# Third weight unit ahead of constants and x by token, second unit by row block, more warm-up, gate-and-up between the residual turns

## The chip, the cores and the metric

The kernel runs on the eight cores of one Trainium2 chip, each a copy of the same program on its own 64 tokens. There is no exchange between cores: keys and values of all 512 tokens are computed on every core. The metric is the device time of the slowest core, in microseconds (us), lower is better. In the text TensorE, ScalarE, VectorE and SP (SyncE, which issues all transfers) are the engines; in the rows PE is TensorE's matmuls, PEld its weight loads, ACT ScalarE, DVE VectorE, SPq SP's issues.

## The reference

One decoder layer on x (512 x 1024, float32), cut to its core:

```python
h = rms_norm(x, attn_norm)
mq, mk, mv, dq, dk, dv = split(h @ w_in)            # 6 parts of 512 columns
mq, mk, dq, dk = rms_norm per head of 64, then rotary positions
moba_out = causal attention in blocks of 256        # 8 heads; with 2 blocks every past block is chosen
diff_out = (softmax(q0 k0) - lam * softmax(q1 k1)) v  # 4 heads of 128, then rms_norm, * 0.2
x = x + concat(moba_out, diff_out) @ w_out
h = rms_norm(x, ffn_norm)
x = x + (silu(h @ w_gate) * (h @ w_up)) @ w_down    # hidden width 2816
```

## The kernel before

**Weights.** All weights come from one array `wt` of 49 units, each 128 x 2048 float32 (1 MB), loaded in order of use by SP (`load`, L277 to L294). Units 0 and 1 are the two halves of the differential keys' matrix (rows 0 to 511 and 512 to 1023 of the model dimension, each as four row blocks of 128 x 512), 2 and 3 those of the MoBA keys, 4 to 7 queries, 8, 9, 10 and 13 values, 11, 12, 14 and 15 the output projection. From 16 on there are 11 groups of the feed-forward: two gate-and-up units (the halves of the model dimension) and one down unit each. A unit lies in one of ten slots or in the place of a tensor that is no longer used; `load` waits until that place is free and SP issues strictly in order.

**Keys and values** are computed in a split form: a weight unit w is divided into a high part (`w_hi`, ScalarE, L326, two slots) and a low part (`w_lo`, VectorE, L541, w minus the high part). x by dimension, times the norm's gain, is divided in the same way, into `h_hi` and `h_lo` by row block k of 8 (L334, L549). `token_rows` (L762) then makes three matmuls of 128 x 512 for a block of 128 tokens and a row block: high by high, low by high, high by low. A unit is 48 such matmuls. Unit 0 is loaded and split by row block (L275, L338, L556), in turn with the first four blocks of x. Unit 1 is loaded whole and split whole (`split_hi(1)`, `split_lo(1)`) and TensorE works it by token block (`kv_unit`, L779).

**The order at the start.** TensorE runs `WARM` = 10 matmuls on zeros (L828), then units 0, 1, 2, 3, then the query units 4 to 7 (L850), which need `own_x_by_dim` times the gain (VectorE, L644, semaphore `hq_s`), then values and attention. SP's queue holds gains, the eight x blocks with the four parts of unit 0 between, unit 1, the constants (0.8 MB), x by token (four parts of 0.5 MB), units 2 and 3, own x by dimension, unit 4, own x, unit 5 and on. ScalarE squares x by token for the row norms (L345), VectorE makes their reciprocal root (L577, `rx_s`), and ScalarE needs it as a scale when it takes a key bank out of PSUM (`k_evacuate`, L349). After that root come ScalarE's split of unit 2, evictions and squares of the four token blocks, and the split of unit 3 behind the fourth eviction (L391 to L403). VectorE has in order: low part of unit 2, `k_rows(0, 0)` (a reduction and three rotary steps), own x by dimension, `k_rows(0, 1)`, `k_rows(0, 2)`, low part of unit 3, `k_rows(0, 3)`, `k_norm(0)` (L641 to L650). `k_norm(0)` waits for the square of own x as well (L399, `own_ss`).

**The order at the end of attention.** The output projection's two halves of 512 columns go to two banks. VectorE adds x and both halves of the bank's rows (L707, L712), TensorE turns a half of the residual (`turn_x2`, L972), VectorE multiplies by the gain into `h2_by_dim` (L717). Half n is what gate-and-up unit n needs. TensorE makes both turns, then `gate_up(0, 0)` and `gate_up(0, 1)`. A unit of gate-and-up is eight matmuls of 512 columns in the trace. The order of the feed-forward is the list `FFN_STEPS`; its last entry is the down unit 48. After it VectorE adds and SP stores.

Of the kernel before, what the change touches and what calls it, by code (L numbers as in the profile page):

```python
# [16 lines left out]
ALU = mybir.AluOpType  # L17
# [89 lines left out]
WARM = 10  # L107
# [10 lines left out]
def build(nc, xT, xtok, xoT, xo, wt, vec, const, out):  # L118
    with ExitStack() as ctx:
# [102 lines left out]
        first_in = [sem(f"first_unit_in{k}") for k in range(4)]  # L222
# [7 lines left out]
        f_hi, f_lo = sem("first_unit_hi"), sem("first_unit_lo")  # L230
# [22 lines left out]
        def raw_wait(engine, u):  # L253

            slot, before, _ = RAW_OF[u]
            engine.wait_ge(raw_in[slot], 16 * (before + (slot != RAW_OF[0][0])))
# [10 lines left out]
        @block.sync  # L267
        def _(sp):

            sp.dma_start(VEC[:], vec).then_inc(vec_in, 16)  # L270
            for k in range(KT):
                sp.dma_start(XT[:, k], xT[:, k]).then_inc(x_in[k], 16)  # L272
                if k < 4:
                    cs = slice(k * COLS, (k + 1) * COLS)
                    sp.dma_start(RAW[RAW_OF[0][0]][:, cs], wt[0][:, cs]).then_inc(first_in[k], 16)  # L275

            def load(u):  # L277
                slot, _, before = RAW_OF[u]
                if before is not None:
                    sp.wait_ge(w_used, before + 1)  # L280
                elif slot == "kn":
                    sp.wait_ge(kt_s, DIFFS)
                elif slot == "sq":
                    sp.wait_ge(kn_s, 2 * TT)
                elif slot == "kt1":
                    sp.wait_ge(sc_s, PAIRS)
                elif slot in ("h0", "h2"):
                    sp.wait_ge(w_used, V_UNITS[1][0] + 1)
                elif slot in ("h1", "h3", "hi0", "hi1"):
                    sp.wait_ge(w_used, V_UNITS[1][1] + 1)  # L290
                elif slot in ("v0", "v1", "kt0"):
                    sp.wait_ge(pv_s, 1)
                    sp.wait_ge(po_s, 1)
                sp.dma_start(RAW[slot][:], wt[u]).then_inc(raw_in[slot], 16)  # L294

            load(1)
            sp.dma_start(CONST[:], const).then_inc(const_in, 16)
            for tt in range(TT):
                sp.dma_start(XTOK[:, tt], xtok[:, tt]).then_inc(xtok_in[tt], 16)  # L299
            load(2)  # L300
            load(3)
            sp.dma_start(XOT[:], xoT).then_inc(xot_in, 16)
            load(4)
            sp.dma_start(XO[:], xo).then_inc(xo_in, 16)
            for u in range(5, UNITS):
                load(u)
            for half in range(2):
                cs = slice(half * COLS, (half + 1) * COLS)
                sp.wait_ge(y_add, half + 1)
                sp.dma_start(out[:, cs], X2[:, cs]).then_inc(stored, 16)  # L310
            sp.wait_ge(stored, 32)
# [6 lines left out]
        def _(act):  # L318
# [13 lines left out]
            for k in range(KT):  # L332
                act.wait_ge(x_in[k], 16)
                nc.scalar.activation(HH[:, k], XT[:, k], ACT.Copy, scale=VEC[:, k:k + 1]).then_inc(hh_s, 1)  # L334
                if k < 4:
                    act.wait_ge(first_in[k], 16)
                    cs = slice(k * COLS, (k + 1) * COLS)
                    nc.scalar.activation(WHI[0][:, cs], RAW[RAW_OF[0][0]][:, cs],  # L338
                                         ACT.Copy).then_inc(f_hi, 1)
            split_hi(1)  # L340
# [51 lines left out]
            split_hi(2)  # L392
# [5 lines left out]
            act.wait_ge(xo_in, 16)  # L398
            nc.scalar.activation(junk, XO[:], ACT.Square, scale=D ** -0.5, accum_out=OWN_MS).then_inc(own_ss, 1)  # L399
# [3 lines left out]
            k_square(0, 3)  # L403
            act.wait_ge(lam_dot, 2)
# [102 lines left out]
        def _(dve):  # L507
# [30 lines left out]
            def split_lo(u):  # L538
                dve.wait_ge(w_hi, SPLIT_NO[u])
# [7 lines left out]
            for k in range(KT):  # L547
# [4 lines left out]
                if k < 4:  # L552
                    dve.wait_ge(f_hi, k + 1)
                    cs = slice(k * COLS, (k + 1) * COLS)
                    raw = RAW_OF[0][0]
                    nc.vector.tensor_tensor(WLO[raw][:, cs], RAW[raw][:, cs], WHI[0][:, cs].bitcast(F32),  # L556
                                            ALU.subtract).then_inc(f_lo, 1)
            split_lo(1)
# [19 lines left out]
            split_lo(2)  # L578
# [46 lines left out]
            def turner(p):  # L625
# [11 lines left out]
                else:  # L637
# [5 lines left out]
            dve.wait_ge(xot_in, 16)  # L643
            nc.vector.tensor_tensor(XOT[:], XOT[:], VEC[:, 0:KT].unsqueeze(2).broadcast_to([P, KT, OWN]),  # L644
                                    ALU.mult).then_inc(hq_s, 1)
# [3 lines left out]
            k_rows(0, 3)  # L649
            k_norm(0)  # L650
# [105 lines left out]
        def _(pe):  # L756
# [18 lines left out]
            def ready(u):  # L775
                pe.wait_ge(w_hi, SPLIT_NO[u])
                pe.wait_ge(w_lo, SPLIT_NO[u])
# [53 lines left out]
            for k in range(4):  # L831
# [4 lines left out]
                for tt in range(TT):  # L836
                    ins = token_rows(tt, tt, k, parts(0, k), k == 0, False)
            ins.then_inc(w_used, 1)
            pe.wait_ge(hh_s, KT)
            pe.wait_ge(hl_s, KT)  # L840
            kv_unit(K_UNITS[0][1], 1, K_BANK[0], k_done, lambda tt: None)

# [137 lines left out]
            turn_x2(0)  # L980
            turn_x2(1)

            def gate_up(j, n):
                u = GU_UNITS[j][n]
                if j == 0:
                    pe.wait_ge(h2_s, n + 1)
# [130 lines left out]
```

## Time and profile before

| | us |
|---|---|
| median of 3 runs (224.34 to 226.76) | 225.63 |
| the profiled execution | 224.75 |
| its slowest core, core 2: span | 223.0 |
| spans of all eight cores | 220.1 to 223.0 |
| core 2: TensorE busy | 205.2 (92%) |
| core 2: VectorE / ScalarE busy | 94.2 / 78.0 |
| transfers of a core | 57.60 MB, mean 258 GB/s |

The span runs from a core's first instruction to its last; the time of an execution is a little longer than the slowest span. The numbers of the profile are those of core 2 where no other is named. Matmuls are pipelined, so their records overlap: the distance between two starts is what one costs. "Releaser" is what ended the idle time ahead of an instruction.

### The profile page before, as it was taken

Reading aid. Unit: us, or ns where it says so; the run is one execution under the profiler, and the core shown is the slowest. Engines: PE = TensorE matmul, PEld = TensorE weight load, DVE = VectorE, ACT = ScalarE, POOL = GpSimd, SP = SyncE. Lnnn points to the kernel's source line nnn. Section 1 sums busy time; section 2 is a strip of 40 time slices with the busy share of each in tenths; the row PEclk is TensorE's granted clock in tenths of the full one; section 3 lists DMA queues with packets and bytes.
Section 4 is the critical chain, followed back from the end, with each engine's and each line's share of the span. In section 5 each row is a group of like instructions: output and inputs, shape, how many; then the busy total and the mean of one; then the engine's idle time right before and its main releaser. Section 6 shows DMA issues by size and latency. Waiting matters only on the chain.

```text
span 223.0 us, 2469 instructions; the slowest of 8 cores (220.1 to 223.0 us)
## 1 busy us (share of the span) xinstructions
PE 205.2 (92%) x944; PEld 123.6 (55%) x944; DVE 94.2 (42%) x195; ACT 78.0 (35%) x131; POOL 1.2 (1%) x5
## 2 busy tenths in 40 slices
PE   7099796999999999999999999886999999999991
PEld 2078584788844886877868776473333333333330
DVE  0364815999922951997421620006332222222212
ACT  2466447451743203733441335131132222222310
POOL 2000000000000000000000000000000000000000
PEclk9769999699999999999999999999799999999999
DMA  5999999999979996003702239999999999999922
GB/s 68 223 345 310 312 329 333 337 351 348 338 245 337 307 344 253 37 0 112 265 3 76 112 115 257 359 326 317 357 334 338 359 326 354 342 337 348 350 84 47
DMA packets 9963, 57.60 MB, mean 258 GB/s; under 512 B 1248, under 2 KB 1248, under 8 KB 3808
## 3 DMA queue, kind: packets, MB, share of 16 engines
q1 hardware_dynamic: 9952, 57.46, 78.3%
q8 instruction: 7, 0.11, 0.2%
q14 instruction: 4, 0.03, 0.0%
HBM read 57.19 MB, written 0.26 MB: 258 GB/s over the span
## 4 chain that ended last, share of the span: by engine, by line
PE 79%; DMA 10%; SPq 5%; DVE 2%; ACT 1%; issue 1%; DVEq 0%; ACTq 0%
PE ps L772 33%; PE ps L766 11%; PE ps L768 10%; PE ps L767 10%; DMA w_raw<-wt 10%; PE ps L822 3%; PE ps L805 3%; SPq L272 3%; PE ps L954 2%; PE ps L794 2%; PE ps L918 2%; SPq L275 1%; PE ps L1001 1%; DVE w_lo L541 1%; ACT w_hi L326 1%; SPq L299 1%
## 5 line engine op out<-in xcount | busy, mean ns | idle before, releaser
L766 PE MATMUL ps<-w_hi,h_hi 128*128 128x512 f32 x128 | 54.3, 424 | 8.9 <-DVE w_lo L556 5.3
L767 PE MATMUL ps<-w_lo,h_hi 128*128 128x512 f32 x128 | 51.9, 406 | 0.0
L768 PE MATMUL ps<-w_hi,h_lo 128*128 128x512 f32 x128 | 51.9, 406 | 0.0
L766 PEld LDWEIGHTS ps<-w_hi,h_hi 128*128 128x128 f32 x128 | 25.0, 196 | 19.0 <-issue 13.6
L768 PEld LDWEIGHTS ps<-w_hi,h_lo 128*128 128x128 f32 x128 | 24.9, 195 | 6.2
L767 PEld LDWEIGHTS ps<-w_lo,h_hi 128*128 128x128 f32 x128 | 25.2, 196 | 5.6
L772 PE MATMUL ps<-w_raw,h_by_dim 128*64 128x512 f32 x96 | 23.3, 627 | 0.0
L735 DVE TENSOR_TENSOR gate_and_up<-gate_and_up_low_rows,ps 64x512 f32<-64x512 f32 x11 | 7.5, 679 | 35.7 <-ACT gate_and_up_low_rows L482 35.7
L541 DVE TENSOR_TENSOR w_lo<-w_raw,w_hi 128x2048 fp32r<-128x2048 f32 x7 | 16.0, 2290 | 13.9 <-ACT w_hi L326 13.8
L482 ACT ACTIVATE gate_and_up_low_rows<-ps 64x512 f32<-64x512 f32 x11 | 6.5, 594 | 32.6 <-PE ps L772 32.6
L326 ACT ACTIVATE w_hi<-w_raw 128x2048 fp32r<-128x2048 f32 x7 | 13.4, 1912 | 12.0 <-DMA w_raw<-wt 12.0
L772 PEld LDWEIGHTS ps<-w_raw,h_by_dim 128*64 128x64 f32 x96 | 6.9, 145 | 12.8 <-issue 12.4
L623 DVE TENSOR_REDUCE small<-ps 128x1 f32<-128x512 f32 x8 | 5.4, 688 | 13.2 <-PE ps L807 13.2
L378 ACT ACTIVATE probs<-ps,small 128x512 f32<-128x512 f32 x8 | 5.5, 689 | 12.6 <-DVE small L623 12.6
L549 DVE SCALAR_TENSOR_TENSOR h_lo<-x_by_dim,gains_by_dim,h_hi 128x512 fp32r<-128x512 f32 x8 | 5.8, 751 | 8.1 <-ACT h_hi L334 8.1
L822 PEld LDWEIGHTS ps<-probs_turner,probs 128*128 128x128 f32 x64 | 8.0, 191 | 1.3 <-issue 1.0
L489 ACT ACTIVATE silu_of_gate<-gate_and_up,small 64x256 f32<-64x256 f32 x11 | 5.6, 508 | 8.3 <-DVE gate_and_up L735 8.3
L822 PE MATMUL ps<-probs_turner,probs 128*128 128x64 f32 (+1 forms) x64 | 8.4, 277 | 0.1
L805 PE MATMUL ps<-k_by_dim,q_by_dim_blocks 128*128 128x512 f32 x16 | 8.3, 599 | 0.0
L744 DVE SCALAR_TENSOR_TENSOR hidden<-gate_and_up,small,silu_of_gate 64x256 f32<-64x256 f32 x11 | 5.2, 477 | 7.0 <-PE ps L1001 5.1
L772 PE MATMUL ps<-w_raw,mixed 128*64 128x512 f32 x32 | 7.3, 597 | 0.6 <-ACT mixed L472 0.6
L334 ACT ACTIVATE h_hi<-x_by_dim,gains_by_dim 128x512 fp32r<-128x512 f32 x8 | 5.6, 720 | 6.2 <-DMA x_by_dim<-xT 6.1
(127 smaller groups left out, 210.9 us busy)
## 6 DMA issues: line engine op xcount, KB each, us to landing
w_raw<-wt SPq DMA_DIRECT2D x31, 1024.0 KB, 26.1
w_raw_h<-wt SPq DMA_DIRECT2D x6, 1024.0 KB, 14.0
w_raw_kt<-wt SPq DMA_DIRECT2D x3, 1024.0 KB, 26.0
x_by_dim<-xT SPq DMA_DIRECT2D x8, 256.0 KB, 8.1
x_by_token<-xtok SPq DMA_DIRECT2D x4, 512.0 KB, 15.8
w_raw_kn<-wt SPq DMA_DIRECT2D x2, 1024.0 KB, 19.6
w_raw_sq<-wt SPq DMA_DIRECT2D x2, 1024.0 KB, 19.9
w_raw_hi<-wt SPq DMA_DIRECT2D x2, 1024.0 KB, 18.2
```

Of the source, the lines that this page charges most:

```text
L272: sp.dma_start(XT[:, k], xT[:, k]).then_inc(x_in[k], 16)
L326: nc.scalar.activation(WHI[slot][:], RAW[RAW_OF[u][0]][:], ACT.Copy).then_inc(w_hi, 1)
L482: nc.scalar.activation(GU_LOW[:], ps[OWN:P, Q_BANK + j % 2], ACT.Copy).then_inc(gl_s, 1)
L541: nc.vector.tensor_tensor(WLO[raw][:], RAW[raw][:], WHI[SPLIT_NO[u] % HI_SLOTS][:].bitcast(F32), ALU.subtract).then_inc(w_lo, 1)
L549: nc.vector.scalar_tensor_tensor(out=HL[:, k], in0=XT[:, k], scalar=VEC[:, k:k + 1], in1=HH[:, k].bitcast(F32), op0=ALU.mult, op1=ALU.subt ...
L735: nc.vector.tensor_tensor(GUS[:], GU_LOW[:], ps[0:OWN, Q_BANK + j % 2], ALU.add).then_inc(gu_s, 1)
L766: nc.tensor.matmul(ps[:, bank], HH[:, k, ts], hi, start=start, stop=False, skip_group_check=True)
L767: nc.tensor.matmul(ps[:, bank], HH[:, k, ts], lo, start=False, stop=False, skip_group_check=True)
L768: return nc.tensor.matmul(ps[:, bank], HL[:, k, ts], hi, start=False, stop=stop, skip_group_check=True)
L772: return nc.tensor.matmul(ps[side * OWN:(side + 1) * OWN, bank, 0:w.shape[1]], rows, w, start=start, stop=stop, skip_group_check=True)
L805: nc.tensor.matmul(bank, QB[:, p].rearrange("p a q -> p (a q)"), KTR[:, p], start=True, stop=False, skip_group_check=True)
L822: ins = nc.tensor.matmul(ps[:, bank, kt * cols:(kt + 1) * cols], PR[:, p % 2, kt * P:(kt + 1) * P], TURN[:, p % 2, 0:cols], start=True, st ...
```

## The change

`WARM` goes from 10 to 30. Unit 1 is loaded, split and multiplied by row block like unit 0: one loop over all eight row blocks on SP, ScalarE, VectorE and TensorE, with semaphores per block. Unit 2 is loaded right behind and split right behind, ahead of the squares of x by token, while constants and x by token follow it in the queue. The counts of splits that others wait for fall by one. Own x is loaded ahead of own x by dimension, and their uses on ScalarE and VectorE come behind the fourth key square and the fourth `k_rows`. The second residual turn comes behind the first gate-and-up unit.

```diff
-WARM = 10
+WARM = 30
@@ SP
             for k in range(KT):
                 sp.dma_start(XT[:, k], xT[:, k]).then_inc(x_in[k], 16)
-                if k < 4:
-                    cs = slice(k * COLS, (k + 1) * COLS)
-                    sp.dma_start(RAW[RAW_OF[0][0]][:, cs], wt[0][:, cs]).then_inc(first_in[k], 16)
+                u, cs = k // 4, slice(k % 4 * COLS, (k % 4 + 1) * COLS)
+                sp.dma_start(RAW[RAW_OF[u][0]][:, cs], wt[u][:, cs]).then_inc(first_in[k], 16)
...
-            load(1)
+            load(2)
             sp.dma_start(CONST[:], const).then_inc(const_in, 16)
             for tt in range(TT):
                 sp.dma_start(XTOK[:, tt], xtok[:, tt]).then_inc(xtok_in[tt], 16)
-            load(2)
             load(3)
+            sp.dma_start(XO[:], xo).then_inc(xo_in, 16)
             sp.dma_start(XOT[:], xoT).then_inc(xot_in, 16)
             load(4)
-            sp.dma_start(XO[:], xo).then_inc(xo_in, 16)
@@ ScalarE
-                if k < 4:
-                    act.wait_ge(first_in[k], 16)
...
+                act.wait_ge(first_in[k], 16)
+                u, cs = k // 4, slice(k % 4 * COLS, (k % 4 + 1) * COLS)
+                nc.scalar.activation(WHI[u][:, cs], RAW[RAW_OF[u][0]][:, cs], ACT.Copy).then_inc(f_hi, 1)
+            split_hi(2)
-            split_hi(1)
...
             act.wait_ge(rx_s, 1)
-            split_hi(2)
             k_evacuate(0, 0)
             k_square(0, 0)
             k_evacuate(0, 1)
             k_square(0, 1)
             k_evacuate(0, 2)
-            act.wait_ge(xo_in, 16)
-            nc.scalar.activation(junk, XO[:], ACT.Square, scale=D ** -0.5, accum_out=OWN_MS).then_inc(own_ss, 1)
             k_square(0, 2)
             k_evacuate(0, 3)
             split_hi(3)
             k_square(0, 3)
+            act.wait_ge(xo_in, 16)
+            nc.scalar.activation(junk, XO[:], ACT.Square, scale=D ** -0.5, accum_out=OWN_MS).then_inc(own_ss, 1)
@@ VectorE
-                if k < 4:
-                    dve.wait_ge(f_hi, k + 1)
...
+                dve.wait_ge(f_hi, k + 1)
+                u, cs = k // 4, slice(k % 4 * COLS, (k % 4 + 1) * COLS)
+                raw = RAW_OF[u][0]
+                nc.vector.tensor_tensor(WLO[raw][:, cs], RAW[raw][:, cs], WHI[u][:, cs].bitcast(F32),
+                                        ALU.subtract).then_inc(f_lo, 1)
+            split_lo(2)
-            split_lo(1)
...
             rsqrt(RX, SS, 1.0, slice(0, P), TT).then_inc(rx_s, 1)
-            split_lo(2)
...
             k_rows(0, 0)
-            dve.wait_ge(xot_in, 16)
-            nc.vector.tensor_tensor(XOT[:], XOT[:], VEC[:, 0:KT].unsqueeze(2).broadcast_to([P, KT, OWN]),
-                                    ALU.mult).then_inc(hq_s, 1)
             k_rows(0, 1)
             k_rows(0, 2)
             split_lo(3)
             k_rows(0, 3)
+            dve.wait_ge(xot_in, 16)
+            nc.vector.tensor_tensor(XOT[:], XOT[:], VEC[:, 0:KT].unsqueeze(2).broadcast_to([P, KT, OWN]),
+                                    ALU.mult).then_inc(hq_s, 1)
             k_norm(0)
@@ TensorE
-            for k in range(4):
+            for k in range(KT):
                 pe.wait_ge(hh_s, k + 1)
                 pe.wait_ge(hl_s, k + 1)
                 pe.wait_ge(f_hi, k + 1)
                 pe.wait_ge(f_lo, k + 1)
                 for tt in range(TT):
-                    ins = token_rows(tt, tt, k, parts(0, k), k == 0, False)
-            ins.then_inc(w_used, 1)
-            pe.wait_ge(hh_s, KT)
-            pe.wait_ge(hl_s, KT)
-            kv_unit(K_UNITS[0][1], 1, K_BANK[0], k_done, lambda tt: None)
+                    ins = token_rows(K_BANK[0] + tt, tt, k, parts(k // 4, k % 4), k == 0, k == KT - 1)
+                    if k == KT - 1 and tt < TT - 1:
+                        ins.then_inc(k_done, 1)
+                if k % 4 == 3:
+                    ins.then_inc(w_used, 1)
...
-            turn_x2(0)
-            turn_x2(1)
             def gate_up(j, n):
                 u = GU_UNITS[j][n]
                 if j == 0:
+                    turn_x2(n)
                     pe.wait_ge(h2_s, n + 1)
```

## Rows read from the trace of the kernel before

**Rows 1.** Spans and granted clocks of the cores.
```profile
core 2: 223.0 us, clock 0.969
...
core 6: 221.3 us, clock 0.992
```

**Rows 2.** Timeline, TensorE of core 2: start, us, operation, idle before it.
```profile
1.19 4.13 PE L829 MATMUL ps<-zeros 128*128 128x512 bf16 x10 [1.19 <-DVE small L545]
...
10.61 0.77 PE L766 MATMUL ps<-w_hi,h_hi 128*128 128x512 f32 x1 [5.29 <-DVE w_lo L556]
...
12.02 0.63 PE L766 MATMUL ps<-w_hi,h_hi 128*128 128x512 f32 x1
...
12.45 0.63 PE L767 MATMUL ps<-w_lo,h_hi 128*128 128x512 f32 x1
...
25.56 0.48 PE L766 MATMUL ps<-w_hi,h_hi 128*128 128x512 f32 x1 [1.44 <-DVE w_lo L541]
...
39.23 0.77 PE L766 MATMUL ps<-w_hi,h_hi 128*128 128x512 f32 x1 [2.19 <-DVE w_lo L541]
...
63.33 5.37 PE L772 MATMUL ps<-w_raw,own_x_by_dim 128*64 128x512 f32 x24
```

**Rows 3.** Windows, core 2: busy PE, PEld, DVE, ACT, POOL; clock, transfer share, GB/s.
```profile
10.00:15.00 5.00, 4.39 (x10) 3.47 (x11) 4.58 (x7) 3.92 (x6) 0.00 (x0) 0.50 1.07 353
...
15.00:16.00 1.00, 1.00 (x6) 0.81 (x5) 0.04 (x1) 0.00 (x0) 0.00 (x0) 0.94 0.96 340
...
39.00:40.00 1.00, 0.77 (x2) 0.71 (x3) 1.00 (x3) 0.81 (x2) 0.00 (x0) 0.50 1.06 369
...
42.00:43.00 1.00, 1.00 (x5) 0.81 (x4) 1.00 (x3) 0.00 (x0) 0.00 (x0) 0.79 1.01 291
```

**Rows 4.** Timeline, ScalarE of core 2.
```profile
31.27 1.06 ACT L345 ACTIVATE probs<-x_by_token 128x1024 f32<-128x1024 f32 x1 [1.25 <-DMA x_by_token<-xtok]
...
34.84 1.92 ACT L326 ACTIVATE w_hi<-w_raw 128x2048 fp32r<-128x2048 f32 x1 [2.42 <-DMA w_raw<-wt]
36.66 0.67 ACT L352 ACTIVATE k_by_token<-ps,small 128x512 f32<-128x512 f32 x1
37.36 0.63 ACT L360 ACTIVATE k_squared<-k_by_token 128x512 f32<-128x512 f32 x1
```

**Rows 5.** Timeline, VectorE of core 2.
```profile
34.04 0.16 DVE L536 SCALAR_TENSOR_TENSOR small<-small 128x4 f32<-128x4 f32 x1
...
39.00 0.68 DVE L603 TENSOR_REDUCE small<-k_squared 128x8 f32<-128x512 f32 x1
...
41.64 0.69 DVE L644 TENSOR_TENSOR own_x_by_dim<-own_x_by_dim,gains_by_dim 128x512 f32<-128x512 f32 x1
...
47.55 2.28 DVE L541 TENSOR_TENSOR w_lo<-w_raw,w_hi 128x2048 fp32r<-128x2048 f32 x1
```

**Rows 6.** Timeline, TensorE of core 2 at the residual turns.
```profile
152.80 0.46 PE L976 MATMUL ps<-constants,residual 64*128 64x64 f32 x4
155.09 0.68 PE L976 MATMUL ps<-constants,residual 64*128 64x64 f32 x4 [1.83 <-DVE residual L712]
155.70 5.01 PE L772 MATMUL ps<-w_raw,h_by_dim 128*64 128x512 f32 x16
```

**Rows 7.** Windows, core 6, columns as in rows 3.
```profile
154.00:156.00 2.00, 1.89 (x12) 0.95 (x14) 1.07 (x6) 1.15 (x2) 0.00 (x0) 1.00 0.97 360
213.00:214.00 1.00, 1.00 (x8) 0.28 (x4) 0.00 (x0) 0.00 (x0) 0.00 (x0) 1.00 0.25 106
```

**Rows 8.** Timelines, TensorE of core 6, then core 2: the last down unit.
```profile
214.92 1.94 PE L772 MATMUL ps<-w_raw,hidden_by_dim 128*64 128x512 f32 x8 [0.51 <-DMA w_raw<-wt]
...
216.62 1.89 PE L772 MATMUL ps<-w_raw,hidden_by_dim 128*64 128x512 f32 x8
```

**Rows 9.** Timeline, VectorE of core 2 after the first turn.
```profile
153.29 0.42 DVE L717 TENSOR_TENSOR h_by_dim<-ps,gains_by_dim 128x256 f32<-128x256 f32 x1 [0.70 <-PE ps L976]
```

**Rows 10.** The page: share of the transfer engines in 40 slices, in tenths.
```profile
DMA  5999999999979996003702239999999999999922
```

More of the change, by code:

```diff
@@ L221, in build @@
         x_in = [sem(f"x_by_dim_in{k}") for k in range(KT)]
-        first_in = [sem(f"first_unit_in{k}") for k in range(4)]
+        first_in = [sem(f"first_rows_in{k}") for k in range(KT)]
         raw_in = {n: sem(f"w_raw_in_{n}") for n in raw_at}
@@ L229, in build @@
         hh_s, hl_s = sem("h_hi_ready"), sem("h_lo_ready")
-        f_hi, f_lo = sem("first_unit_hi"), sem("first_unit_lo")
+        f_hi, f_lo = sem("first_rows_hi"), sem("first_rows_lo")
         w_hi, w_lo, w_used = sem("w_hi_ready"), sem("w_lo_ready"), sem("w_used")
@@ L255, in raw_wait @@
             slot, before, _ = RAW_OF[u]
-            engine.wait_ge(raw_in[slot], 16 * (before + (slot != RAW_OF[0][0])))
+            engine.wait_ge(raw_in[slot], 16 * (before + (slot not in (RAW_OF[0][0], RAW_OF[1][0]))))
         def bank_done(engine, done, units, c, tt):
@@ L334, in _ @@
                 nc.scalar.activation(HH[:, k], XT[:, k], ACT.Copy, scale=VEC[:, k:k + 1]).then_inc(hh_s, 1)
-                if k < 4:
-                    act.wait_ge(first_in[k], 16)
-                    cs = slice(k * COLS, (k + 1) * COLS)
-                    nc.scalar.activation(WHI[0][:, cs], RAW[RAW_OF[0][0]][:, cs],
-                                         ACT.Copy).then_inc(f_hi, 1)
-            split_hi(1)
+                act.wait_ge(first_in[k], 16)
+                u, cs = k // 4, slice(k % 4 * COLS, (k % 4 + 1) * COLS)
+                nc.scalar.activation(WHI[u][:, cs], RAW[RAW_OF[u][0]][:, cs], ACT.Copy).then_inc(f_hi, 1)
+            split_hi(2)
             junk = PR[:].rearrange("p a n -> p (a n)")
@@ L538, in split_lo @@
             def split_lo(u):
-                dve.wait_ge(w_hi, SPLIT_NO[u])
+                dve.wait_ge(w_hi, SPLIT_NO[u] - 1)
                 raw = RAW_OF[u][0]
@@ L551, in _ @@
                                                op1=ALU.subtract).then_inc(hl_s, 1)
-                if k < 4:
-                    dve.wait_ge(f_hi, k + 1)
[L554 to L557, printed above, removed]
-            split_lo(1)
+                dve.wait_ge(f_hi, k + 1)
[4 more added lines that the diff above has]
+            split_lo(2)
             dve.wait_ge(const_in, 16)
@@ L775, in ready @@
             def ready(u):
-                pe.wait_ge(w_hi, SPLIT_NO[u])
-                pe.wait_ge(w_lo, SPLIT_NO[u])
+                pe.wait_ge(w_hi, SPLIT_NO[u] - 1)
+                pe.wait_ge(w_lo, SPLIT_NO[u] - 1)
             def kv_unit(u, half, bank, done, between):
```

## The prediction

> **What bounds the kernel now.** I read the cores first: the slowest core sets the time, core 2 with 223.0 us, and core 6 takes 221.3 us [rows 1]. The profiled execution took 224.75 us, so 1.75 us lie around the slowest span. Its time is 0.88 us under the median of the three runs, 225.63 us.
>
> Then I read TensorE in order of time, because the page has it busy for 92% of the span. Ahead of 63.33 us, where the query units begin, core 2 loses time in three places [rows 2]: TensorE stands idle from the end of the warm-up, 5.32 us, to 10.61 us; it waits 1.44 us for the low part of unit 1; it waits 2.19 us for the low part of unit 2. Half clock comes on top. The matmuls at 12.02 and 12.45 us stand 0.43 us apart, those of unit 1 0.235 us (48 of them from 25.56 us to 39.23 - 2.19 = 37.04 us, where the last one's longer end of some 0.2 us counts too). The windows show 0.50 of the clock (1.2 GHz) from 10 us to 15.1 us and again from 39 to 42.4 us; each stretch begins after an idle time [rows 3]. At 0.19 us a matmul the first costs 10.5 x 0.19 = 2.0 us, the second 8 x 0.19 = 1.5 us.
>
> The third thing to see is a second chain beside TensorE, x by token to the split of unit 3. The last part of x by token is there at 31.27 us, and unit 2, 1 MB behind it in the queue, at 34.84 us [rows 4]. ScalarE squares, VectorE makes the reciprocal root (ends 34.20 us), then come ScalarE's first eviction and square, and VectorE turns three token rows and only then subtracts for unit 3, which ends at 49.83 us [rows 5]. TensorE ends unit 2 at 63.33 - 11.3 = 52.0 us, so that chain has only 2.2 us to spare now.
>
> At the back, TensorE waits 1.83 us between the two residual turns, then runs the first gate-and-up matmuls at half clock [rows 6]. Core 6 has the same turns at full clock [rows 7]. And on core 6 the last down unit waits for its weights until 214.92 us [rows 8]; this core is bound by transfers at the end, which core 2, starting that unit at 216.62 us, doesn't show.
>
> **Part 1, more warm-up.** Ten warm-up matmuls take 4.13 us [rows 2], 0.43 us apart at the lower level. With 30 there are two ends. If the clock doesn't rise, they end at 1.19 + 30 x 0.43 = 14.1 us, 3.5 us after TensorE would have its first pair. If it rises after 4 us, as it did 4.5 us into the first stretch and 3.2 us into the second [rows 2, 3], they end at about 1.19 + 4 + 20 x 0.22 = 9.6 us (the 0.22 is an estimate, half of 0.43) and the first units run at full clock, worth the 2.0 us. I take the second. But see part 3: with either end TensorE is done with units 0 to 2 before unit 3 is ready, so this part is costed at nothing. Its cover is the wait ahead of unit 3; without that it is worth between +2.0 and -3.5 us.
>
> **Part 2, unit 1 by row block.** Four more splits of 512 columns replace two splits of 2048 (1.92 us on ScalarE, 2.29 us on VectorE), in step with the eight x blocks. The 1.44 us wait goes. TensorE takes 12 matmuls a pair, 12 x 0.235 = 2.8 us, and a pair of 512 KB arrives in about 1.8 us (1 MB in 3.57 us [rows 4]), so no later pair is late. Units 0 and 1 take 96 x 0.235 = 22.5 us from 10.61 us: 33.1 us, against 36.9 us. The price is four more issues on SP's queue, in front of unit 2, constants and x by token. The queue holds more than it can move at that time, so I take nothing; the other end is four issues of some 0.5 us, 2 us later.
> The row shows 353 GB/s in the stretch from 10 to 15 us, where mostly pieces of 256 KB move [rows 3], no less than the 340 GB/s of the next microsecond. The Trainium skill (DMA: Bandwidth & Descriptors, "Rules for kernel authors" and "Measured") speaks against such pieces: transfers of at least 1 MiB are wanted for 75% of peak. By it the four pieces would cost some 2 us each in fixed time if nothing else were in flight; by the row, with others in flight, nothing.
>
> **Part 3, the new queue order.** Unit 2 now goes ahead of 0.8 MB of constants and 2 MB of x by token. By the 3.57 us for 1 MB it lands some 10 us earlier, about 25 us [rows 4]; split, it is ready at 25 + 1.9 + 2.3 = 29.3 us, ahead of 33.1. The 2.19 us wait and the 1.5 us of half clock behind it go. TensorE ends unit 2 at 33.1 + 11.3 = 44.4 us.
> What is late next: x by token. Its last byte now has the place in the queue that unit 2's had, so it lands at 34.84 instead of 31.27 us. From landing to the reciprocal root: 34.20 - 31.27 = 2.93 us [rows 4, 5], so 37.8 us. Eviction and square take 1.33 us (36.66 to 37.99 us); VectorE begins its first row at 39.2 us, against 39.00 us before. From there to the end of unit 3's low part is 49.83 - 39.00 = 10.83 us [rows 5]; own x by dimension (0.60 us of it) is moved behind, which leaves 10.23 us. Unit 3 is ready at 49.4 us, and TensorE starts it at 49.5 us instead of 52.0 us.
> So TensorE waits 49.5 - 44.4 = 5.1 us where before it waited 2.2. After such a wait the clock is at half (as after the 5.29 us [rows 2, 3]); the restart costs between 1.5 us (39.23 us) and 2.0 us (10.61 us). I take 1.7. Unit 3 ends at 49.5 + 11.3 + 1.7 = 62.5 us, against 63.33: 0.8 us won on core 2. Bounds: no fall of the clock, 2.5 us won; 2 us of later issues as well, 1.2 us lost. The same sum on the other cores, with their own times for these steps, gives from 0.7 us lost (core 1) to 1.2 won (core 0) and 0.7 won on core 6. Of the 3.8 us won by 33.1 us nearly nothing arrives.
> Moved with it: own x lands earlier, own x by dimension later by 0.5 MB, 1.8 us; both are wanted after 52 us on VectorE and ScalarE and before 62.5 us on TensorE. The root for the first key norm waits for own x's square, now after the last key square; VectorE reaches it at 49.4 + 2.7 + 0.7 = 52.8 us. Nothing waits. The first slot of w_hi is free after 48 matmuls, about 22 us, before unit 2 needs it.
>
> **Part 4, first gate-and-up unit between the turns.** Same work, other order. Now: first turn 152.80, wait, second turn 155.09, both units of 8 matmuls each from 155.70 to 160.71 us [rows 6]. After: first turn to 153.26, VectorE's h to 153.71 [rows 9], the first unit from 153.8 us. Eight such matmuls at full clock take 1.89 us, of which 0.15 us is the last one's end [rows 8], so the second turn runs from 155.55 to 155.95 us (x is ready for it at 155.09), h to 156.4, the second unit to 158.3 us. That is 2.4 us on core 2, 1.05 us in order and 1.35 us in clock, as TensorE is busy across the place where the clock fell. On a core that kept its clock (core 6 [rows 7]) it is an estimated 0.85 us. Cover of the root for the second norm: TensorE's first gate-and-up unit takes the place of the wait, and nobody needs the root before 159 us.
>
> **Who gets it.** Core 2 by TensorE: 223.0 - 0.8 - 2.4 = 219.8 us. But the last weights don't come earlier by part 4: the queue works without a gap from the 25th of the page's 40 slices, 134 us, to the end of the loads [rows 10], and its start moves only by the front part. Core 6 would be at 221.3 - 0.7 = 220.6 us, held by them [rows 1, 8]. Core 6's transfer engines were busy a quarter of the time from 213 to 214 us, so some of the 16 finish late [rows 7].
> The Trainium skill (DMA: Bandwidth & Descriptors, "Why a DMA increments its semaphore by 16 and not by 1") says that a transfer is spread over up to 16 engines that finish independently; the trace agrees with its 0.25 share. By that rule core 2's own last unit may be the one that waits, which is rival C.
> The slowest of eight comes to about 220.7 us, 2.3 us less, or 224.75 - 2.3 = 222.5 us. As the profiled execution lies 0.88 us under the median, I set 222.9 us.
>
> **Rivals.**
> A, forecast: the front cancels, the back gives 2.3: 222.9 us (222.0 to 224.0). Chance 0.45.
> B, the front gains too: x by token lands early enough, or the clock stays up ahead of unit 3, worth the 1.7 us, and transfers at the end move with it: 221.1 us (220.0 to 222.0). For it: the pieces of x by token are in flight together. Against: a wait of 5 us. Chance 0.20.
> C, the last weights hold the end: core 2's last unit may land at any time up to 216.62 us now. If it is just that late, core 2 keeps only the front's 0.8 us: 223.9, to 225 us. Chance 0.20.
> D, slower: the wait ahead of unit 3. One mechanism: each microsecond by which x by token lands after 34.84 us is a microsecond on TensorE and on the queue that starts from it. With d us more the time is 222.9 + d: the median is passed from d = 2.7, and 1% over it from d = 5. I set d at 3.6, as if one more unit of 1 MB went ahead of it: 226.5 us. For it: the last part now lands 1 MB of transfer later by the rows, and SP issues four more transfers in front. Against: its place in the queue is that of unit 2, read from a row. Chance 0.15.
>
> **Numbers.** A measurement of this kernel can tell about 1% from no change, 2.26 us. Faster by more (under 223.37 us): B, and two thirds of A, 0.50. Within: the rest of A, C without its far end, the near part of D, 0.39. Slower (over 227.9 us): the far end of D, and what no case names, 0.11. The range holds A, C, most of B and the near half of D, 220.2 to 226.2 us, some 8 in 10; the forecast's own is 222.0 to 224.0.
>
> **What would show it.** Right: no wait of TensorE at units 1 and 2; one of about 5 us at the first matmul of unit 3, released by VectorE's subtraction, with 0.50 of the clock behind it; x by token's last square at about 35 us; query units from about 62 us; no 1.83 us wait at the turns and full clock after; a wait for weights at the last down units on more than one core. Wrong: unit 3 starting before 47 us or after 51 us; the last down unit never waiting and a span under 219 us; a warm-up still running at 11 us with units 0 and 1 behind it at half clock, which would show that part 1 costs something after all only if unit 2 ended after 49.5 us.

## The result and the profile after

| | before | after |
|---|---|---|
| median, us (five runs each) | 226.67 (224.34 to 245.25) | 250.01 (248.00 to 251.05) |
| ratio | 1 | 1.106 (1.099 to 1.113), slower |
| profiled execution, us | 224.75 | 250.73 |
| spans of its cores, us | 220.1 to 223.0 | 217.9 to 248.0 |
| transfers of a core | 57.60 MB in 9963 packets | 57.61 MB in 10396 packets |

The view of the cores comes first here too.

```profile
core 2: 217.9 us, clock 0.980
core 3: 223.4 us, clock 0.985
core 4: 247.8 us, clock 0.855
...
core 7: 248.0 us, clock 0.857
```

One program, and four of its cores take 23 to 30 us more than the other four. The line of the granted clock on the page (slowest core, 40 slices of 6.2 us, in tenths) shows when:

```profile
PEclk9999999957988888888888888888888888889998
```

From slice 12 to slice 36 the clock stands at 8 tenths, where before it was at 9 (90% or more) outside the idle places. The windows of core 4 (columns as in rows 3) give the level and both edges:

```profile
63.00:64.00 1.00, 1.00 (x5) 0.80 (x5) 1.00 (x1) 0.97 (x3) 0.00 (x0) 0.94 0.42 164
64.00:65.00 1.00, 1.00 (x5) 0.83 (x4) 1.00 (x2) 0.97 (x3) 0.00 (x0) 0.81 0.32 131
...
222.00:224.00 2.00, 2.00 (x12) 0.73 (x10) 0.48 (x1) 0.60 (x2) 0.00 (x0) 0.81 1.01 324
224.00:226.00 2.00, 2.00 (x12) 0.57 (x10) 0.00 (x0) 0.00 (x0) 0.00 (x0) 1.00 0.99 344
```

0.81 is neither of the two levels of [rows 3]. TensorE pays in full: the 24 query matmuls that took 5.37 us [rows 2] take 6.53 us below, 5.37 / 6.53 = 0.82. Some 160 us at 0.81 hold 30 us of lost work if TensorE never waits; the slowest of cores 4 to 7 is 24.6 us longer than the slowest of cores 0 to 3. All five executions of the changed kernel had such cores, so the 1.106 sets executions with the low clock against the four shorter ones of the kernel before (the fifth took 245.25 us). The low clock comes and goes between executions of one program, always on both cores of a pair (0 and 1, 2 and 3, and so on), so the experiments count the executions with a "low pair" (both cores with a mean clock under 0.945 over the span), and their ratios leave these out, with a few others that lasted over 1.5% longer than their kernel's shortest or had cores 0 to 3 and 4 to 7 over 1% apart.

The Trainium skill (TensorE: Matmul & The Clock Gate, Part 1) tells of a limiter at 13/16 = 0.81 that takes a whole die once three of its cores run dense matmuls. The level agrees, 0.81. In the profiled execution one half of the chip (cores 4 to 7) is low and the other is not, though all eight run the same matmuls. The reach doesn't always agree: one execution of the changed kernel had spans of 244.7 244.6 221.8 227.7 243.0 246.2 225.8 223.1 us, one pair of each die low, the other not. And on core 4 the low clock ended at 224.0 us with TensorE as busy as before, as the last window shows.

The front by itself, TensorE of core 4 (rows 2 are its counterpart):

```profile
1.19 8.06 PE L822 MATMUL ps<-zeros 128*128 128x512 bf16 x30 [1.19 <-DVE small L540]
...
10.41 0.47 PE L759 MATMUL ps<-w_hi,h_hi 128*128 128x512 f32 x1 [1.15 <-DVE w_lo L550]
...
34.82 0.47 PE L759 MATMUL ps<-w_hi,h_hi 128*128 128x512 f32 x1 [1.69 <-DVE w_lo L536]
...
53.71 0.77 PE L759 MATMUL ps<-w_hi,h_hi 128*128 128x512 f32 x1 [7.41 <-DVE w_lo L536]
...
67.81 6.53 PE L765 MATMUL ps<-w_raw,own_x_by_dim 128*64 128x512 f32 x24
```

The warm-up lifts the clock and ends at 9.3 us (forecast 9.6; up to 10.5 us on core 0), units 0 and 1 run at full clock, and the wait ahead of unit 3 (53.71 us) is 7.4 us instead of the 5.1 forecast; over the eight cores it is 3.9 to 8.3 us. ScalarE of core 4 shows why (counterpart of rows 4):

```profile
30.43 1.92 ACT L324 ACTIVATE w_hi<-w_raw 128x2048 fp32r<-128x2048 f32 x1 [3.04 <-DMA w_raw<-wt]
...
38.87 1.06 ACT L341 ACTIVATE probs<-x_by_token 128x1024 f32<-128x1024 f32 x1 [0.63 <-DMA x_by_token<-xtok]
```

Unit 2 lands at 30.4 us, not at about 25, and the last part of x by token at 38.87 us, not at 34.84. Over the cores it lands between 32.1 and 38.9 us, where before all eight had it between 29.3 and 31.5.

At the back, TensorE of core 0, a core with the full clock (counterpart of rows 6):

```profile
147.40 3.84 PE L946 MATMUL ps<-moba_probs_by_key,v_by_token 128*128 128x128 f32 x32 [0.78 <-ACT v_by_token L366]
...
155.39 0.46 PE L968 MATMUL ps<-constants,residual 64*128 64x64 f32 x4
156.36 1.94 PE L765 MATMUL ps<-w_raw,h_by_dim 128*64 128x512 f32 x8 [0.52 <-DVE h_by_dim L710]
158.23 0.46 PE L968 MATMUL ps<-constants,residual 64*128 64x64 f32 x4
159.21 1.94 PE L765 MATMUL ps<-w_raw,h_by_dim 128*64 128x512 f32 x8 [0.52 <-DVE h_by_dim L710]
```

The second turn has no wait; each of the two units waits 0.52 us for VectorE. From the first matmul of the last attention product (147.40 us) to the end of the second gate-and-up unit (161.15 us) are 13.75 us. Before, the same stretch took 14.3 us on core 0 (from 143.78 to 158.10 us) and 15.9 us on core 2 (from 144.81 to 160.71 us).

### The profile page after: what moved, and what is told of

Read it like the earlier page. It is cut to its first block, busy times and chain, and to the rows that moved or that the text cites. A ratio compares the mean times of both kernels' runs of the same rounds, so it can differ in the third digit from the quotient of the medians.

```text
span 247.9 us, 2521 instructions; the slowest of 8 cores (217.9 to 248.0 us)
## 1 busy us (share of the span) xinstructions
PE 229.7 (93%) x961; PEld 136.6 (55%) x964; DVE 94.7 (38%) x198; ACT 78.9 (32%) x134; POOL 1.2 (0%) x5
## 2 busy tenths in 40 slices
DMA packets 10396, 57.61 MB, mean 232 GB/s; under 512 B 1296, under 2 KB 1296, under 8 KB 4368
## 4 chain that ended last, share of the span: by engine, by line
PE 76%; DVE 5%; issue 1%; ACT 1%; DVEq 0%
PE ps L765 34%; PE ps L759 9%; PE ps L760 9%; PE ps L761 9%; PE ps L798 4%; PE ps L815 4%; PE ps L946 2%; PE ps L910 2%; PE ps L787 2%; PE ps L991 1%; DVE w_lo L536 1%; DVE k_by_token L588 1%; DVE k_by_token L590 1%; DVE small L596 1%; DVE times_sin L587 1%
## 5 line engine op out<-in xcount | busy, mean ns | idle before, releaser
L759 PE MATMUL ps<-w_hi,h_hi 128*128 128x512 f32 x128 | 56.3, 440 | 10.3 <-DVE w_lo L536 8.9
L760 PE MATMUL ps<-w_lo,h_hi 128*128 128x512 f32 x128 | 54.1, 423 | 0.0
L761 PE MATMUL ps<-w_hi,h_lo 128*128 128x512 f32 x128 | 54.0, 422 | 0.0
L761 PEld LDWEIGHTS ps<-w_hi,h_lo 128*128 128x128 f32 x128 | 26.7, 209 | 5.9
L765 PE MATMUL ps<-w_raw,h_by_dim 128*64 128x512 f32 x96 | 25.3, 668 | 1.0 <-DVE h_by_dim L710 1.0
L536 DVE TENSOR_TENSOR w_lo<-w_raw,w_hi 128x2048 fp32r<-128x2048 f32 x6 | 13.7, 2290 | 12.9 <-ACT w_hi L324 12.9
L324 ACT ACTIVATE w_hi<-w_raw 128x2048 fp32r<-128x2048 f32 x6 | 11.4, 1907 | 13.3 <-DMA w_raw<-wt 13.3
L765 PEld LDWEIGHTS ps<-w_raw,h_by_dim 128*64 128x64 f32 x96 | 7.0, 149 | 14.3 <-issue 12.8
L616 DVE TENSOR_REDUCE small<-ps 128x1 f32<-128x512 f32 x8 | 5.5, 688 | 19.9 <-remote 14.7
L374 ACT ACTIVATE probs<-ps,small 128x512 f32<-128x512 f32 x8 | 5.5, 688 | 14.5 <-DVE small L616 12.5
L822 PE MATMUL ps<-zeros 128*128 128x512 bf16 x30 | 8.1, 435 | 1.2 <-DVE small L540 1.2
L765 PE MATMUL ps<-w_raw,own_x_by_dim 128*64 128x512 f32 x32 | 8.9, 705 | 0.0
L765 PE MATMUL ps<-w_raw,hidden_by_dim 128*64 128x512 f32 x32 | 8.7, 672 | 0.0
```

Of the source, the lines that this page charges most:

```text
L324: nc.scalar.activation(WHI[slot][:], RAW[RAW_OF[u][0]][:], ACT.Copy).then_inc(w_hi, 1)
L536: nc.vector.tensor_tensor(WLO[raw][:], RAW[raw][:], WHI[SPLIT_NO[u] % HI_SLOTS][:].bitcast(F32), ALU.subtract).then_inc(w_lo, 1)
L759: nc.tensor.matmul(ps[:, bank], HH[:, k, ts], hi, start=start, stop=False, skip_group_check=True)
L760: nc.tensor.matmul(ps[:, bank], HH[:, k, ts], lo, start=False, stop=False, skip_group_check=True)
L761: return nc.tensor.matmul(ps[:, bank], HL[:, k, ts], hi, start=False, stop=stop, skip_group_check=True)
L765: return nc.tensor.matmul(ps[side * OWN:(side + 1) * OWN, bank, 0:w.shape[1]], rows, w, start=start, stop=stop, skip_group_check=True)
```

## The experiments

Two questions: what calls up the low clock, and what the change does without it. Theories: (W) the 30 warm-ups call it up; (G) the long wait ahead of unit 3, with all cores starting again at once, does. And for the undisturbed time: x by token is late because unit 2 went ahead of it, or because unit 1 goes in pieces.

**One part taken back, one part alone (first chip).**

```diff
-WARM = 30      # changed kernel
+WARM = 10
```

> The changed kernel with the 10 warm-up matmuls of before. Theory 1 (the 20 added warm-up matmuls, and the full clock they give from the first unit on, bring on the granted clock of 0.81 from about 64 us): the clock stays at 0.96 to 0.99 on all cores in nearly every run, slowest span 222 to 225 us, ratio 0.99 to 1.01. Theory 2 (the wait of 7 us ahead of unit 3 and the restart of all cores after it bring it on): most runs still show cores at 0.86, 244 us and more, ratio 1.08 to 1.11. Theory 3 (units 0 and 1 by row block, or the queue order): as theory 2 here.

Measured 1.008 (1.003 to 1.012), median 229.59 us, a low pair in 1 of 12 executions. Three executions of 231.3 to 231.5 us had no low pair and are outside that ratio; with them it is 1.011.

```diff
-WARM = 10      # kernel before
+WARM = 30
```

> The kernel before with 30 warm-up matmuls and nothing else. Theory 1: cores at 0.86 in most runs, 245 us or more, ratio 1.08 to 1.10. Theories 2 and 3: ratio 0.99 to 1.0, as the 2 us of half clock in unit 0 go on some cores but the end waits for unit 2 and its weights anyway.

Measured 1.000 (0.994 to 1.006); a low pair in 8 of 12, against 12 of 29 of the kernel before on this chip. So the kernel before has low pairs as well, and the extra warm-ups buy it nothing. Eight of 12 is more than 12 of 29, but with counts this small chance alone gives such a difference about once in eight times.

```diff
+            turn_x2(0)      # changed kernel, both turns ahead again
+            turn_x2(1)
-                    turn_x2(n)
```

> The changed kernel with both residual turns ahead of the first gate-and-up unit, as before. All theories: the clock has fallen at 64 us, long before the turns, so this stays slow, ratio 1.10 to 1.12. Were the turns the cause, it would be at 1.00.

Median 245.73 us, a low pair in 6 of 7, so no ratio; the one execution without took 230.26 us. So the low clock comes without the turns apart.

```diff
-            turn_x2(0)      # kernel before, turns apart
-            turn_x2(1)
+                    turn_x2(n)
```

> The kernel before with the first gate-and-up unit between the two turns and nothing else. My sum for this part: 1 to 2.4 us less on TensorE by core, held on some cores by the last weights; ratio 0.990 to 0.997 and the clock as before. If the last weights hold all cores, ratio 1.00.

Measured 0.999 (0.995 to 1.002). What the turns win ahead of the feed-forward is lost at its end, where seven of eight cores now wait for the weights of their last down unit (before: two of eight). TensorE, core 3:

```profile
212.57 1.94 PE L772 MATMUL ps<-w_raw_h,hidden_by_dim 128*64 128x512 f32 x8 [1.25 <-DMA w_raw_h<-wt]
...
217.52 1.94 PE L772 MATMUL ps<-w_raw,hidden_by_dim 128*64 128x512 f32 x8 [0.54 <-DMA w_raw<-wt]
```

**The queue order and the wait (second chip).** First the changed kernel as it is:

> The changed kernel itself, for comparison in the same visit. If its fall to 0.81 belongs to the kernel, most executions have at least one pair of cores at 0.86 mean clock (in the first measurement 5 of 5), and 1 of 12 or so of the variant with 10 warm-ups. If it belonged to the chip or the hour, it is as rare here as in the kernel before.

1.012 (1.007 to 1.016), a low pair in only 1 of 6, where it was 5 of 5 at first. How often it comes differs from chip to chip or visit to visit, and the kernel before doesn't follow (6 of 17 here).

```diff
-            load(2)      # changed kernel; unit 2 and its split behind x by token again
             sp.dma_start(CONST[:], const).then_inc(const_in, 16)
...
+            load(2)
```

> The changed kernel (30 warm-ups) with unit 2 loaded and split behind x by token again, as before; unit 1 stays by row block. Front: x by token lands some 3 us earlier, the wait ahead of unit 3 goes, one of some 2 us ahead of unit 2 comes; undisturbed executions at 0.99 to 1.00 of the kernel before. Theory 1 (warm-ups alone): the clock falls in most executions all the same. Theory 2 (the long wait and restart ahead of unit 3 does it): falls as rarely as in the kernel before, 1 or 2 of 6.

1.014 (1.006 to 1.021), 0 of 6. The same with 10 warm-ups:

> The one above with 10 warm-ups. Against the variant with 10 warm-ups and the new queue order (1.0076): if the order costs the front its time, this is at 0.99 to 1.00. Falls of the clock rare by theory 1.

1.015 (1.010 to 1.020), 0 of 6. Putting the order back doesn't bring the time back: a wait of 4.8 to 9.4 us then stands ahead of unit 2. What both orders share is unit 1 in pieces.

```diff
+            pe.wait_ge(k_ev, 1)      # changed kernel, ahead of unit 3
+            for _ in range(40):
+                nc.tensor.matmul(ps[:, 0], ZERO[:, 0:P], ZERO[:], start=True, stop=True, skip_group_check=True)
```

> The changed kernel with 40 matmuls on zeros in the wait ahead of unit 3, so that TensorE neither stands still nor falls to half clock there (the added matmuls compute nothing that is used). Undisturbed executions 1.5 to 2 us faster than the changed kernel's. Theory 2 in its form that the restart from idle does it: falls become rare. Theory 1, or that TensorE's dense work itself does it: falls as often as in the changed kernel, or more often.

1.006 (1.002 to 1.009), 1 of 13. The fill reaches across the wait and keeps the clock at 1.00 (TensorE, core 4):

```profile
46.50 8.58 PE L839 MATMUL ps<-zeros 128*128 128x512 bf16 x39
```

Against f1 that is 0.6% less, about the 1.7 us of the restart, but the intervals overlap. The fill is too long on seven of the eight cores: there unit 3 was ready 1.9 to 5.7 us before TensorE began it (2.3 us on core 3, the slowest; 0.2 us on core 4, the eighth). What a shorter fill would give wasn't tried. As f1 itself had hardly a low pair on this chip, this run doesn't tell (G) from (W).

**Pieces against order (third chip).**

```diff
-                sp.dma_start(RAW[RAW_OF[u][0]][:, cs], wt[u][:, cs]).then_inc(first_in[k], 16)
+                if k < 4:      # changed kernel; unit 1 in one transfer behind the x blocks
+                    sp.dma_start(RAW[RAW_OF[0][0]][:, cs], wt[0][:, cs]).then_inc(first_in[k], 16)
+            sp.dma_start(RAW[RAW_OF[1][0]][:], wt[1]).then_inc(first_in[4], 16)
```

> The changed kernel with unit 1 loaded in one transfer behind the eight x blocks; splits and matmuls stay by row block. If the four pieces of 256 KB are what makes x by token land late (33 to 40 us where my sum said 34.8), its last square moves some 2 us earlier on the slow cores and undisturbed executions are at 1.00. If it is the place behind unit 2, it stays where it was and the ratio is 1.01.

0.996 (0.991 to 1.000); the changed kernel stood at 1.012 on the second chip, and its one execution without a low pair on this chip (g4 below, 228.23 us) is 1.6% above the 224.7 us of g1's six. A low pair in 7 of 13. The edit joins the four pieces and also puts them behind the last x block, so it tests the two together. x by token is there at 32.7 to 36.2 us on all cores (g4 below: 32.0 to 41.0).

```diff
+            load(2)      # kernel before: only unit 2 and its split ahead, own x moved with it
             sp.dma_start(CONST[:], const).then_inc(const_in, 16)
...
-            load(2)
```

> The kernel before with unit 2 loaded and split ahead of constants and x by token, own x and own x by dimension in the changed order; unit 1 whole, 10 warm-ups, turns together. If the queue order alone makes the front slower: TensorE waits some 5 us ahead of unit 3, query units from 63 to 67 us, ratio 1.005 to 1.015. If it needs the row blocks as well, 1.00.

0.994 (0.990 to 0.997), 0 of 12; query units from 58.5 to 62.6 us. The order by itself gains.

```diff
             load(1)      # kernel before, with the turns apart; own x and own x by dimension moved as in the change
-            sp.dma_start(CONST[:], const).then_inc(const_in, 16)
             for tt in range(TT):
                 sp.dma_start(XTOK[:, tt], xtok[:, tt]).then_inc(xtok_in[tt], 16)
             load(2)
+            sp.dma_start(CONST[:], const).then_inc(const_in, 16)
...
             split_lo(1)      # VectorE: the tables from the constants come behind this
+            dve.wait_ge(ss_s, TT)
+            rsqrt(RX, SS, 1.0, slice(0, P), TT).then_inc(rx_s, 1)
+            split_lo(2)
...
             k_rows(0, 1)
+            split_lo(3)
             k_rows(0, 2)
-            split_lo(3)
```

> An attempt at a better version: the kernel before with the turns apart, the constants loaded behind unit 2 (so that x by token and unit 2 both land 0.8 MB earlier), the tables made from them behind unit 2's low part, unit 3's low part one token row earlier, own x behind. Chain by the rows of before: reciprocal root at 31.8, unit 2 ready at 36.6, unit 3 at 47.5 us; query units from about 60.5 us instead of 62. Ratio 0.990 to 0.995 if the last weights follow, 1.00 if they hold the end.

0.984 (0.979 to 0.989), median 222.54 us, 0 of 6. Between the x blocks and x by token the queue now holds only unit 1, in one transfer. ScalarE, core 7, and TensorE, core 2:

```profile
28.81 1.06 ACT L345 ACTIVATE probs<-x_by_token 128x1024 f32<-128x1024 f32 x1 [0.76 <-DMA x_by_token<-xtok]
```

```profile
34.57 0.47 PE L766 MATMUL ps<-w_hi,h_hi 128*128 128x512 f32 x1 [0.86 <-DVE w_lo L541]
...
57.22 5.37 PE L772 MATMUL ps<-w_raw,own_x_by_dim 128*64 128x512 f32 x24
```

x by token lands at 25.9 to 28.9 us on the eight cores, core 2 waits 0.86 us for unit 2 and no core waits for unit 3, and the query units begin at 57.2 to 61.8 us.

The changed kernel once more, on this chip:

> The changed kernel once more, to count executions in which a pair of cores falls to a mean clock under 0.94 beside the kernel before in the same visit: so far 5 of 5 and 1 of 6. If it is the kernel, at least half; if the chip, as often as in the kernel before. Undisturbed 1.01.

Median 247.66 us, a low pair in 5 of 6. The sixth, 228.23 us, is the profiled one, and shows what the change costs without the low clock. ScalarE of core 7, then its TensorE:

```profile
41.02 1.06 ACT L341 ACTIVATE probs<-x_by_token 128x1024 f32<-128x1024 f32 x1 [0.47 <-DMA x_by_token<-xtok]
```

```profile
55.87 0.77 PE L759 MATMUL ps<-w_hi,h_hi 128*128 128x512 f32 x1 [7.05 <-DVE w_lo L536]
...
220.14 1.94 PE L765 MATMUL ps<-w_raw,hidden_by_dim 128*64 128x512 f32 x8
```

| core | 0 | 1 | 2 | 3 | 4 | 5 | 6 | 7 |
|---|---|---|---|---|---|---|---|---|
| unit 3 starts, us | 46.86 | 53.02 | 48.44 | 54.86 | 48.70 | 55.40 | 53.58 | 55.87 |
| last down unit starts, us | 211.75 | 217.99 | 213.57 | 219.07 | 213.97 | 219.33 | 217.63 | 220.14 |

The distance is 163.9 to 165.3 us on every core: each microsecond by which unit 3 is late arrives at the end. And the cores differ by 9 us because their transfers ran at different speed. Windows of core 5 of this run, and of core 4 of the kernel before:

```profile
10.00:35.00 25.00, 23.29 (x100) 18.28 (x98) 12.03 (x16) 11.27 (x15) 0.00 (x0) 1.00 0.97 269
```

```profile
10.00:35.00 25.00, 17.10 (x67) 13.48 (x67) 12.64 (x33) 12.84 (x19) 0.00 (x0) 0.86 1.01 322
```

The transfer engines are as busy (0.97 and 1.01) but move 269 and 322 GB/s. The same window over the profiled executions of this study: with unit 1 in pieces (ten) the eight cores' mean is 306 GB/s and the worst core of an execution 242 to 297, with unit 1 in one transfer (ten) 318 and 287 to 322. So it is in part the pieces, and in part differs from one execution to the next.

SP's rows show a second way in which the pieces delay x by token: it is issued later. Core 4 of the changed kernel, then of the kernel before:

```profile
15.55 7.45 SPq L298 DMA_DIRECT2D x_by_token<-xtok  x4
```

```profile
11.32 4.52 SPq L299 DMA_DIRECT2D x_by_token<-xtok  x4
```

The fourth of these issues ends at 18.5 to 21.8 us (mean of the eight cores) in the ten executions with pieces, and at 12.5 to 15.2 us in the ten without. Between g1 (15.0 us) and g4 (21.5 us), one edit apart, it is 6.5 us. Four pieces are three issues more than one transfer, and SP takes 0.4 to 2.9 us for one issue in front of x by token in g4; why so long stays open. The last square of x by token, latest of the eight cores, stands at 38.9 to 42.6 us in the eight with pieces and unit 2 ahead, and at 35.99 to 37.6 us in the three with unit 1 in one transfer and unit 2 ahead (g1, g2, h4).

**Same pairs, other warm-up (fourth chip).**

> The changed kernel with 10 warm-ups, now in the same visit as with 30. If the warm-up count brings on the fall to 0.81: at most 1 execution in 6 has a low pair of cores, undisturbed 1.01. If the rest of the change does: as often as with 30.

1.011 (1.007 to 1.015), a low pair in 1 of 11.

> The changed kernel, 30 warm-ups, beside it. Low pairs in most executions if this chip is like the first, the second and the fourth visit's (5 of 5, 6 of 7 without the turns apart, 5 of 6), in few if it is like the third's (1 of 6).

1.017 (1.013 to 1.022), 5 of 8. With g3's kernel and 30 warm-ups:

> The best version so far (constants behind unit 2, turns apart, ratio 0.984, no low pair in 6 executions) with 30 warm-ups and nothing else changed. Its waits at units 1 to 3 are under 6 us and its front is the earliest. Warm-up theory: low pairs appear, in half of the executions on a chip where the changed kernel shows them. Wait theory (a long wait ahead of unit 3 does it): none. Undisturbed 0.98 to 0.99.

0.992 (0.989 to 0.996), 2 of 10. That is no better than g3 with its 10 warm-ups (0.984, third chip). And g1's kernel with 10:

> The changed kernel with unit 1 in one transfer and 10 warm-ups. Warm-up theory: low pairs vanish (7 of 13 executions had them with 30), undisturbed 0.995 as with 30, since the wait ahead of unit 3 hides what the warm-up gives.

0.999 (0.995 to 1.002), 1 of 13.

**The better version again, and without the turns.**

> The best version (10 warm-ups, constants behind unit 2, turns apart) once more, on another visit: 0.980 to 0.990 undisturbed if its gain is real and not the chip's; low pairs in at most 1 of 6 executions.

0.985 (0.978 to 0.991), 1 of 6. Six of eight cores wait for their last weights.

> The same with both turns ahead of the gate-and-up units. If the turns apart are worth their 1 to 2.4 us where the front is early, this is 0.005 to 0.010 slower than its neighbour; if the last weights hold the end as in the lone trial of the turns (0.9987), the two are equal within 0.003.

0.986 (0.980 to 0.993), 4 of 7. Within the intervals the turns give nothing here either.

**The low pairs together.** Executions with a low pair, out of all (the first 1/5 of the kernel before goes by its time alone, 245.25 us):

| kernel | 30 warm-ups | 10 warm-ups |
|---|---|---|
| the changed kernel | 5/5, 1/6, 5/6, 5/8 | 1/12, 1/11 |
| with the turns together | 6/7 | |
| with unit 1 in one transfer | 7/13 | 1/13 |
| with unit 2 behind x by token | 0/6 | 0/6 |
| with the wait filled | 1/13 | |
| the kernel before | 8/12 | 1/5, 12/29, 6/17, 3/22, 9/26, 7/11 |
| the better version | 2/10 | 0/6, 1/6 |
| that with the turns together | | 4/7 |
| the kernel before, only the turns apart; only unit 2 ahead | | 3/12; 0/12 |

In the changed kernel and in that with unit 1 in one transfer, 23 of 38 executions with 30 warm-ups had a low pair, and 3 of 36 with 10. Those counts mix chips, but side by side it holds too: on the fourth chip 5 of 8 (h2) against 1 of 11 (h1), on the first 6 of 7 (e3, turns together) against 1 of 12 (e1). (G) alone falls: e1 and h1 keep the wait, 10 warm-ups take the low pairs away; and in the profiled execution cores 0 and 3 waited 7.5 and 8.3 us ahead of unit 3 and kept their clock. (W) alone is no full account: the second chip and the better version hardly showed it, and the kernel before has low pairs with 10, more often (21 of 55 beside e1 and h1) than the changed kernel with 10 (2 of 23).

Sorted by the mean clock of the lowest pair (the higher of its two cores), the executions fall into three groups: 0.81 to 0.82 (251 to 255 us), 0.85 to 0.88 (240 to 251 us) and 0.92 to 0.94 (233 to 242 us). Of the 16 of the changed kernel with 30 warm-ups, 15 are in the middle group, the one that was profiled. The kernel before was in it in only 9 of the 105 executions whose clocks are known, and in the lightest group in 22. So what the 30 warm-ups raise, in the changed kernel, is the middle group: 15 of 25, against 2 of 23 with 10. Why it begins at 64 us in the profiled execution, some 55 us after the warm-up and 10 to 12 us after these cores start again at unit 3, and why in pairs, stays open.

## Why the prediction was wrong

The forecast was 222.9 us in a range up to 226.2; the result is 250.01, on the side that was given 0.11, and by a cause that none of the rivals named.

- **Part 1, "costed at nothing"**: this step failed, a term put at nothing that cost over 20 us. The sum was right about what the warm-up does by itself (it ends at 9.3 us, units 0 and 1 run at full clock, and e2 measures 1.000), but it took the clock behind the front as given. With 30 warm-ups the changed kernel had a low pair in 16 of 25 executions, with 10 in 2 of 23; an execution with one takes 9 to 23 us more than one without on the same chip. In the first measurement it was 5 of 5, hence 1.106. That the warm-up count does this is shown for the changed kernel; in the kernel before (8 of 12 against 12 of 29) and in the better version (2 of 10 against 1 of 12) it isn't, so what else of the change it needs stays open. The trace of before held no stretch at 0.81, and its three executions lay within 1.1%.
- **Part 2, "I take nothing"** for the pieces: failed. The 1.44 us wait went, but the pieces cost: h4 against h1, on one chip, is 1.2%, some 3 us, and g1's executions against g4's one 1.6%. In both comparisons unit 1 also moves behind the last x block. The other end that the sum named, four issues of some 0.5 us, was too small as well: with the pieces SP ends the issues of x by token some 6 us later (g4 against g1), though only three issues are added, as the four pieces replace one transfer. The row I leaned on, 353 GB/s from 10 to 15 us, holds one core's rate with other transfers in flight; it is one core and 5 us, and says nothing of the core that comes off worst. The rule of the Trainium skill that I weighed against it (DMA: Bandwidth & Descriptors, "Rules for kernel authors"), at least 1 MiB per transfer, spoke for this side. The fixed cost of some 2 us a transfer that the same page gives ("Latency and other measured facts") would make 8 us for four, an estimate; the runs have about 3 in all.
- **Part 3, "it lands at 34.84"**: the landing failed, the chain behind it held. From the last square of x by token to the end of unit 3's low part are 49.4 - 34.84 = 14.6 us in the forecast and 14.7 us on core 4 (38.87 to 53.56). The landing was 38.87, 4.0 us later. With unit 1 whole the place in the queue held: in g2 the last part lands at 32.2 to 36.0 us on the eight cores, around the forecast 34.84, and that order gains (0.994). With the pieces it didn't: x by token was issued later (on core 4 by 23.0 us, before by 15.8), and the cores' mean rate was lower.
- **Part 4**: right in its place, without effect on the end. 14.3 to 13.75 us on a core that kept its clock is 0.6 us (forecast 0.85), against core 2's 15.9 us it is 2.15 (forecast 2.4). Alone it gives 0.999 (e4), because the last weights hold the end, which is rival C's mechanism.
- **Rival D** was the mechanism of the time without the low clock (f1 1.012, h2 1.017). By its own formula a landing at 41.02 us gives 222.9 + 6.2 = 229.1 us; g4's execution took 228.23. Its chance was set too low because it was reasoned for one core, and the slowest of eight counts. The sum's last step is loose too: it names 0.88 us between the profiled execution and the median, and adds 0.4 to 222.5.

Units 0 and 1 were as forecast: on core 4 they run from 10.41 to 34.82 - 1.69 = 33.13 us with no wait in between (forecast 33.1). Missed as well: the wait ahead of unit 2 was to go, and is still 1.69 us on core 4 and 0.7 to 2.2 us on four others, since unit 2 landed late, on core 4 5 us after my 25. Held: a wait of several microseconds at unit 3 that VectorE's subtraction ends, and no wait at the turns.

## What to carry to other kernels

Price an edit at nothing only for the time it covers, not for what it does to the chip: a warm-up whose gain is hidden by a later wait is to be left out. Keep transfers whole where something behind them is waited for, look at when SP issues what is waited for, and judge a queue by its worst core. What is needed last, here the constants, goes behind what is needed next: with VectorE's order changed to match and own x moved, that makes the kernel 1.6% faster (0.984, and 0.985 again; without the turns apart 0.986). How much of it each of these moves brings wasn't tried.

## What the runs showed of the hardware

The granted clock of TensorE had a third level beside 0.50 and 1.00: 0.81, on cores 4 to 7 of one profiled execution. It began at 63.5 to 65.2 us, held while TensorE was busy and ended at 223.8 to 224.8 us with TensorE still busy. In no other profiled execution is a core's mean clock under 0.95; of the rest only the mean clocks are known, low always on both cores of a pair, in some executions of nearly every kernel here. Some pairs have a mean of 0.81 over the whole span (executions of 251 to 255 us), so there it must have begun near the start.

Equal cores with equal queues moved 269 to 341 GB/s in the same 25 us of one execution (g4), with transfer engines nearly always busy; the trace of before, 322 to 331, was the most even of all. In g4 the even core of each pair had 318 to 341 GB/s and the odd one 269 to 297, and each pair together 610 to 615: what one core of a pair moved more, the other moved less. Other executions are less regular (h2: 558 to 621 by pair).
